# Modulation vectors: column-wise dot products on VectorE replaced by a running sum and a matmul with a column of ones

### What is the reference?

```
c_act = jax.nn.silu(c)                              # (1, 2048)
mod   = c_act @ w_ada[l] + b_ada[l]                 # (2048) x (2048, 6*2048): six vectors of 2048
modf  = c_act @ w_ada_final + b_ada_final           # two more
...
h = modulate(rms_norm(x, g_mix[l]), sh1, sc1)       # second block, attention
x = x + gt1[:, None, :] * (o @ w_out[l])
...
return modulate(rms_norm(x, g_final), shf, scf)     # the end
```

### What does the change do?

`w_ada` is no longer transposed: a piece now has 128 inputs on the partitions and 2048 outputs along the free dimension. VectorE multiplies a piece by one scalar per partition (a column of silu(`c`)) and adds it to a running sum `ada_acc` of 128 x 2048, over 16 pieces. Then TensorE sums over the partitions: 16 matmuls in the program with 128 x 128 of `ada_acc` as weights and one column of ones as the moving operand, into 16 columns of PSUM bank 6 (step `ada_turn`, two projection pieces after the last of the 16). One piece later VectorE adds the bias from there into `mod` (`ada_put`). This happens eight times. `c_row`, with its matmuls and copies, goes away.

```diff
--- before.py
+++ after.py
@@ -295,7 +295,7 @@
         if a is not None:
             out.append((i, ("ada", a)))
             if a % 16 == 15:
-                out.append((i + 1, ("ada_put", a // 16)))
+                out += [(i + 2, ("ada_turn", a // 16)), (i + 3, ("ada_put", a // 16))]
         if i == 6:
             out.append((i, ("forget",)))
         if i == 8:
@@ -356,7 +356,7 @@
 
 FIRST_STEPS = [("turn_x", 0), ("split_x", 0), ("first_split",), ("turn_x", 1), ("split_x", 1), ("split_x", 2)]
 
-FIRST_NORM = {("tok", 0, 0): [("c_row",), ("turn_x", 2), ("split_x", 3)],
+FIRST_NORM = {("tok", 0, 0): [("turn_x", 2), ("split_x", 3)],
               ("tok", 0, 1): [("turn_x", 3), ("split_x", 4), ("squares", 0), ("squares", 1), ("squares", 2),
                               ("squares", 3)],
               ("tok", 1, 1): [("x_rows",)],
@@ -435,10 +435,7 @@
         elif kind == "score":
             take(s, 4 + n_score % 2)
             n_score += 1
-        elif kind == "c_row":
-            for n in range(4):
-                take(("c_row", n), 4 + n)
-        elif kind == "turn":
+        elif kind in ("turn", "ada_turn"):
             take(s, 6)
         elif kind in ("value", "subnorm", "forget"):
             take(s, 7)
@@ -579,7 +576,7 @@
     raw = sb("raw", [P, RAW, CHUNK_ELEMS])
     w_head = sb("w_head", [P, SPLITS, CHUNK_ELEMS], F32R)
     w_tail = sb("w_tail", [P, SPLITS, CHUNK_ELEMS], F32R)
-    c_row = sb("c_row", [P, CHUNK_ELEMS])
+    ada_acc = sb("ada_acc", [P, CHUNK_ELEMS])
     h_head = sb("h_head", [P, KT, T], F32R)
     h_tail = sb("h_tail", [P, KT, T], F32R)
     mixed = sb("mixed", [P, KT, T])
@@ -872,11 +869,6 @@
                     sl = slice(*SPLIT_TILES[j])
                     tile_ready(act, j, l)
                     act.activation(h_head[:, sl, :], mixed[:, sl, :], ACT.Copy).then_inc(sem["h_head"], 1)
-                elif kind == "c_row":
-                    for n in range(4):
-                        ps = full(act, ("c_row", n), l)
-                        act.activation(c_row[:, n * 512:(n + 1) * 512], ps[:, :], ACT.Copy)\
-                           .then_inc(free_sem(("c_row", n), l), 1)
                 elif kind == "x_rows":
                     ps = full(act, s, l)
                     act.activation(rrow[:, :], ps[:, 0:T], ACT.Copy).then_inc(free_sem(s, l), 1)
@@ -1187,15 +1179,13 @@
                     ps = bank_for(pe, s, l)
                     pe.matmul(ps[:, 0:T], ones, o_c[:, 1, :], start=True, stop=True)\
                         .then_inc(full_sem(s, l), 1)
-                elif kind == "c_row":
-
-                    pe.wait_ge(sem["setup_dve"], 3)
-                    for n in range(4):
-                        ps = bank_for(pe, ("c_row", n), l)
-                        for k in range(4):
-                            ins = pe.matmul(ps[:, k * P:(k + 1) * P], repeated_column(c_col[:, 2, 4 * n + k:4 * n + k + 1]),
-                                            ident, start=True, stop=True)
-                        ins.then_inc(full_sem(("c_row", n), l), 1)
+                elif kind == "ada_turn":
+
+                    pe.wait_ge(sem["ada_done"], at("ada_done", 16 * s[1] + 15, l))
+                    ps = bank_for(pe, s, l)
+                    for k in range(KT):
+                        ins = pe.matmul(ps[:, k:k + 1], ada_acc[:, k * P:(k + 1) * P], ones[:, 0:1], start=True, stop=True)
+                    ins.then_inc(full_sem(s, l), 1)
             x_done(pe, DEPTH - 1)
 
     @block.vector
@@ -1332,21 +1322,27 @@
                     piece = ("ada", l * ADA_PIECES + i)
                     ring = slot[piece]
                     dve.wait_ge(sem[f"raw{ring}"], at(f"raw{ring}", piece, 0, 16))
-                    if i == 0 and l == 0:
-                        for n in range(4):
-                            freed(dve, ("c_row", n), 0)
-                    at_mod = l * 4 + j
-                    dve.tensor_tensor_reduce(out=raw[:, ring, :], in0=raw[:, ring, :], in1=c_row[:, :], scale=1.0,
-                                             scalar=0.0, op0=ALU.mult, op1=ALU.add,
-                                             accum_out=mod[:, at_mod, k:k + 1]).then_inc(sem["ada_done"], 1)
+                    if k == 0:
+                        if j or l:
+                            full(dve, ("ada_turn", (j - 1) % 4), l if j else l - 1)
+                        ins = dve.tensor_scalar(ada_acc[:, :], raw[:, ring, :], c_col[:, 2, k:k + 1],
+                                                None, ALU.mult)
+                    else:
+                        dve.wait_ge(sem["ada_done"], at("ada_done", i - 1, l))
+                        ins = dve.scalar_tensor_tensor(out=ada_acc[:, :], in0=raw[:, ring, :],
+                                                       scalar=c_col[:, 2, k:k + 1], in1=ada_acc[:, :],
+                                                       op0=ALU.mult, op1=ALU.add)
+                    ins.then_inc(sem["ada_done"], 1)
                 elif kind == "ada_put":
-                    dve.wait_ge(sem["ada_done"], at("ada_done", 16 * s[1] + 15, l))
-                    dve.wait_ge(sem["consts"], 16 * CONST_LOADS)
-                    at_mod = l * 4 + s[1]
-                    ins = dve.tensor_tensor(mod[:, at_mod, :], mod[:, at_mod, :], ada_bias[:, at_mod, :], ALU.add)
+                    turned = ("ada_turn", s[1])
+                    ps = full(dve, turned, l)
+                    at_mod = slice(l * 4 + s[1], l * 4 + s[1] + 1)
+                    dve.tensor_tensor(mod[:, at_mod, :], ps[:, 0:KT].rearrange("p (a k) -> p a k", a=1),
+                                      ada_bias[:, at_mod, :], ALU.add)\
+                       .then_inc(free_sem(turned, l), 1)
                     if (l, s[1]) == (DEPTH - 1, 3):
 
-                        chain.link(ins)
+                        freed(dve, turned, l)
                         chain.link(dve.scalar_tensor_tensor(out=mod[:, 7, :], in0=mod[:, 7, :], scalar=1.0,
                                                             in1=ada_bias[:, 8, :], op0=ALU.add, op1=ALU.mult))
                 elif kind == "low_stats":
@@ -2747,7 +2743,8 @@
                            i[:, None] < i[None, :], np.broadcast_to(np.tile(np.arange(32), 2), (P, 64)), strict_e,
                            i[:, None] % WINDOW], 1).astype(np.float32)
     assert late.shape[1] == N_LATE
-    w_ada = np.concatenate([a["w_ada_2"][0].T, a["w_ada_final_2"].T]).reshape(8 * KT, P, D)
+    w_ada = np.concatenate([a["w_ada_2"][0].reshape(KT, P, 6, D).transpose(2, 0, 1, 3),
+                            a["w_ada_final_2"].reshape(KT, P, 2, D).transpose(2, 0, 1, 3)]).reshape(8 * KT, P, D)
     b_ada = np.concatenate([a["b_ada_2"][0], a["b_ada_final_2"], a["g_final_2"]]).reshape(9, KT, P).transpose(2, 0, 1)
     par, lam = first_parameters(a["norm_g"], a["mla_q_norm_g"], a["mla_kv_norm_g"], a["b_forget"],
                                 [a["lambda_q1"], a["lambda_k1"], a["lambda_q2"], a["lambda_k2"]],
```

### Where does the old version spend its time?

One profiled execution on the slowest core, in us unless ns is written; L12 is line 12 of the kernel. 1 busy time (PEld: TensorE's weight loads), 2 busy tenths in 40 slices (PEclk: granted clock), 3 DMA queues, 4 the chain that ended last, 5 costly groups with the idle time before them and its releaser, 6 DMA issues. The chain is left out here.

```text
span 2321.2 us, 35662 instructions
## 1 busy us (share of the span) xinstructions
PE 2163.9 (93%) x14469; PEld 1637.1 (71%) x14469; DVE 1376.1 (59%) x2161; ACT 729.2 (31%) x1320; POOL 37.2 (2%) x62
## 2 busy tenths in 40 slices
PE   7999999999999999899999979998888888888886
PEld 6899999888999998798898755554444444444443
DVE  6778889987788899765555553333333333333334
ACT  6444545545345544566555320000000000000001
POOL 0000000000000000020000000000000000000000
PEclk9999999999999999999999989999999999999998
DMA  9788877888887778664344279999999999999996
GB/s 350 302 322 309 289 269 292 325 338 314 326 312 271 262 291 339 262 246 146 136 146 146 91 290 428 431 430 430 431 429 431 430 429 432 430 430 431 429 430 287
DMA packets 72497, 760.75 MB, mean 328 GB/s; under 512 B 8096, under 2 KB 11200, under 8 KB 13888
## 3 DMA queue, kind: packets, MB, share of 16 engines
q1 hardware_dynamic: 72240, 758.41, 81.7%
q10 hardware_dynamic: 144, 0.79, 0.1%
HBM read 756.22 MB, written 2.95 MB: 327 GB/s over the span
## 5 line engine op out<-in xcount | busy, mean ns | idle before, releaser
L1219 DVE TENSOR_TENSOR s_w_tail<-s_raw,s_w_head 128x1024 fp32r<-128x1024 f32 x292 | 343.7, 1217 | 17.5 <-ACT s_w_head L824 17.2
L1005 PE MATMUL b_ps<-s_h_head,s_w_head 128*128 128x256 f32 x1184 | 341.3, 288 | 0.0
L824 ACT ACTIVATE s_w_head<-s_raw 128x1024 fp32r<-128x1024 f32 x292 | 294.4, 1051 | 140.4 <-DMA s_raw<-in_w 87.2
L1006 PE MATMUL b_ps<-s_h_tail,s_w_head 128*128 128x256 f32 x1184 | 334.8, 283 | 0.0
L1007 PE MATMUL b_ps<-s_h_head,s_w_tail 128*128 128x256 f32 x1184 | 334.8, 283 | 0.0
L1339 DVE CUSTOM_DVE_ANT_0 s_raw<-s_raw,s_c_row 128x2048 f32<-128x2048 f32 x128 | 291.9, 2281 | 0.0
L2447 PE MATMUL b_ps<-s_raw,s_window 128*64 128x256 f32 x2048 | 227.6, 380 | 39.0 <-DMA s_raw<-in_w_up 19.9
L2447 PEld LDWEIGHTS b_ps<-s_raw,s_window 128*64 128x64 f32 x2048 | 155.2, 137 | 116.5 <-issue 31.7
L1005 PEld LDWEIGHTS b_ps<-s_h_head,s_w_head 128*128 128x128 f32 x1184 | 226.8, 192 | 5.5 <-issue 5.3
L1006 PEld LDWEIGHTS b_ps<-s_h_tail,s_w_head 128*128 128x128 f32 x1184 | 226.9, 192 | 0.2
L1007 PEld LDWEIGHTS b_ps<-s_h_head,s_w_tail 128*128 128x128 f32 x1184 | 226.7, 191 | 0.0
(11 more groups left out here) (357 smaller groups left out, 3477.3 us busy)
## 6 DMA issues: line engine op xcount, KB each, us to landing
s_raw<-in_w SPq DMA_DIRECT2D x198, 1024.0 KB, 5.3
s_raw<-in_w_ada SPq DMA_DIRECT2D x128, 1024.0 KB, 6.0
s_raw<-in_w_gate SPq DMA_DIRECT2D x16, 4096.0 KB, 32.8
s_raw<-in_w_up SPq DMA_DIRECT2D x16, 4096.0 KB, 30.6
s_raw<-in_w_down SPq DMA_DIRECT2D x32, 2048.0 KB, 26.9
s_down<-in_w_down SPq DMA_DIRECT2D x16, 2048.0 KB, 27.3
s_spare<-in_w_gate SPq DMA_DIRECT2D x8, 4096.0 KB, 32.9
s_down<-in_w_gate SPq DMA_DIRECT2D x8, 4096.0 KB, 32.9
```

What stands on the lines that cost most here:

```text
L824: act.activation(w_head[:, g % SPLITS, cols], raw[:, ring, cols], ACT.Copy)\
L1005: pe.matmul(out, head, m_head, start=first, stop=False, skip_group_check=True)
L1006: pe.matmul(out, head, m_tail, start=False, stop=False, skip_group_check=True)
L1219: dve.tensor_tensor(w_tail[:, g % SPLITS, cols], raw[:, slot["w", g], cols], w_head[:, g % SPLITS, cols].bitcast(F32), ALU.subtract)\
```

### How fast was the old version?

| | |
|---|---|
| time, median of 3 runs | 2323.77 us (2323.22 to 2325.35) |
| time of the profiled execution | 2323.22 us, span 2321.2 us |
| TensorE (PE) busy | 2163.9 us, 93% |
| VectorE (DVE) busy | 1376.1 us, 59% |
| ScalarE (ACT) busy | 729.2 us, 31% |
| GpSimd (POOL) busy | 37.2 us, 2% |
| mean granted TensorE clock | 0.989 |
| DMA moved | 760.75 MB, mean 328 GB/s |

### What did the forecast say?

The prediction took TensorE to bound the kernel where the change acts: 2323.8 us before, plus 28 us for 256 added matmul instructions, less 3.6 us for the removed c_row, gave 2348 us, range 2337 to 2355.

### Faster or slower?

New time over old: 1.0156, so slower.

| | before | changed |
|---|---|---|
| time, median | 2324.56 us (4 runs) | 2360.12 us (4 runs, 2359.39 to 2362.82) |
| span of the profiled execution | 2321.2 us | 2358.5 us |
| mean granted TensorE clock | 0.989 | 0.983 |
| TensorE instructions | 14469 | 14693 |
| TensorE busy | 2163.9 us | 2203.4 us |

The changed kernel takes 1.0156 times as long (95% interval 1.0143 to 1.0170), 35.6 us more. The forecast was 24 us more.

A forecast was written before the change was run, and what follows sets the result against it.

The forecast's parts named there:

- TensorE bounds the first part, and what is added lengthens the run one for one: From 60 to 1000 us TensorE is busy 932.11 of 940 us, so work added to its queue lengthens the run equally.
- A one-column step costs a weight load, about 0.11 us: In the added TensorE matmuls the weight load sets the pace, unhidden: 256 instructions at 0.11 us, 28 us.
- VectorE's new form costs the same: The 128 VectorE reductions, 2281 ns each plus 80 ns accumulator read, become scalar_tensor_tensor at about 2350 ns, eight cheaper: no change.
- Waits under 1 us: With the turn two pieces after its last reduction and the put one later, TensorE and VectorE each wait under 1 us.
- The sum, 2323.8 + 28 - 3.6: Whole run: time before, plus 28 us of added TensorE matmuls, less 3.6 us for removed c_row, gives 2348 us.
- The way to the other side, one-column steps below 0.03 us and 2322 us: Added matmuls cost 8 us in all, paid for by the removed start and lighter VectorE: 2322 us; faster given 0.03.

### Why the prediction missed: the turns were priced rightly, the clock behind them was left out

The main cause of the slowdown is eight turns (bursts of 16 one-column matmuls, 32 in the trace) put into the queue of an engine that had no idle time: 8 x 3.49 = 27.9 us, less 3.57 us for the `c_row` matmuls that went away, 24.3 us. On top come about 12 us because the granted TensorE clock falls to half for a few microseconds at or behind six of the eight turns. The kernel went from 2324.6 to 2360.1 us; 2348 were forecast, with 2337 to 2355 as the range.

- **TensorE bounds the first part, and what is added lengthens the run one for one: the first half is right, the second too low.** TensorE was busy in 932 of 940 us between 60 and 1000 us, and what was added there lengthened the run by its own 27.9 us and by 12 us more, through the clock: the second part begins 35.9 us later, and the rest of the program adds little more (37.3 us at the end of the span).
- **A one-column step costs a weight load, about 0.11 us: right.** Measured were 0.109 us. With 128 moving columns instead of one, a turn took the same 3.49 us, so up to 128 columns the moving side has no share. The Trainium skill, TensorE: Matmul & The Clock Gate, section "LDWEIGHTS (loading the stationary operand)", gives the time of a load as the number of weight columns divided by 1.2 in ns; for 128 columns that is an estimate of 107 ns, and the trace agrees at a granted clock of 1.00, with 109 ns.
- **VectorE's new form costs the same: right.** 2343 ns were measured for the running sum, 2350 forecast. With each turn cut to a single matmul (1.2 us for all eight), and all of VectorE's work kept, the second part began at 966.9 us, 3.4 us earlier than in the kernel before, in a single run.
- **Waits under 1 us: nearly.** TensorE had none at the turns; VectorE waited 1.5 us in all for them, off the path.
- **The sum, 2323.8 + 28 - 3.6: this step failed, by a term that it did not have.** It took all work on TensorE at full clock. Granted clock was 0.84 in the 11 us from the start of four turns, 0.69 in two, 1.00 in two. That is 3.5 us at the lower clock four times and 6.8 us twice, 27.6 us together. At the lower clock the projection matmuls started 0.213 us apart and not 0.120, so 0.44 of this time was lost, 12 us. 24.3 + 12 = 36, against 35.9 measured at the start of the second part; a difference early in the run (granted clock 0.86 against 0.72 between 50 and 62 us, with TensorE partly idle in both kernels) can move this by up to 1.5 us. The sum was otherwise sound: with 128 moving columns, and so without the fall of the clock, the time was 2348.5 us. That this meets the forecast to half a microsecond is in part luck, as at the start of the second part the same kernel was 25.3 us behind, and not 24.3.
- **The way to the other side, one-column steps below 0.03 us and 2322 us: it did not come, and it was added up too low.** 2323.8 + 8 - 3.6 is 2328 us, and a lighter VectorE, which does not bound this part, has no row that makes it pay for the other 6.
- **What makes the clock fall.** With 128 columns of ones in place of one, and nothing else changed, the granted clock was 1.00 behind all eight turns and the time 2348.5 us. In the kernel before, with eight one-column turns put in and all else kept, it was 0.84 behind all eight and the time 2363.2 us. So it is the narrow moving operand, and neither VectorE nor an idle gap: by the profile TensorE was busy in 11.00 of 11 us from the start of every turn of the changed kernel, and in at least 10.78 in the other. (A one-column matmul counts as busy from its start to its modelled end, so this says that the queue had no gap, and not how much of the array worked.) With each turn cut to one matmul of 16 columns (two instructions) the clock stayed at 1.00, so a burst so short does not bring the fall; that run changed the length and the width together. Where between these cases the fall sets in, by width or by length, was not run. Why two turns of the changed kernel escaped is open; the same turns did not in the other kernel.

The same page of the Trainium skill, section "Part 1: The HAM clock gate", tells of a clock gate that grants half or full clock by how busy TensorE has been recently. The two levels agree with this trace. The table in its section "Why this matters for your kernels" warns of idle gaps between bursts of matmuls; here the granted clock fell with no gap in the profile, behind a row of one-column matmuls, and the measurement decides.

The rows that the prediction quoted held a hint. The narrow matmuls from which the weight load was read, with 32 columns, stood at a granted clock of 0.50. They had an idle time of 5.75 us before them, so this alone proved nothing, but it should have widened the range upward.

### What carries over to other kernels?

A partition sum by a column of ones costs the weight loads of all that is summed, here 32 steps of 0.109 us for 128 x 2048 in fp32. On a TensorE without idle time it is paid in full, and a VectorE with slack that already does the reduction is cheaper: its share of the work cost the same in both kernels (292 + 10 us before, 291 us after). Where one-column matmuls must stand in a busy stream, try a wider moving operand: 128 columns cost the same 3.49 us a turn and gave back 11.6 us over eight turns (2360.1 to 2348.5 us). When new work on TensorE is narrow, add a term for the granted clock behind it. Price it by the starts of the matmuls at either level (0.213 us against 0.120 here, so 0.44 us a microsecond) and not by the share of the clock, and read PEclk in short stretches, since the mean over the run moved only from 0.989 to 0.983.

### What did the runs show of the hardware that was not expected?

- The granted clock fell to its lower level in a stream without idle time: 0.84 or 0.69 over the 11 us from the start of a burst of 32 one-column matmuls of 3.49 us, in 6 of 8 places in one kernel and in 8 of 8 in another; in 0 of 8 with 128 columns, and in 0 of 8 with bursts of two instructions of 16 columns.
- 1 and 128 moving columns cost the same behind a 128 x 128 fp32 weight load: 3.49 us for 32 steps.
- Halving the granted clock did not double the distance of the projection matmuls (128 x 256): 0.120 us at 1.00, 0.213 at 0.50.
- A tensor_scalar of 128 x 2048 in float32 took 1278 ns, where scalar_tensor_tensor took 2343.
